# Two transformer blocks with a delta net: fewer PSUM banks per pair step, earlier l2 steps and table loads, raw output gates

## The diff under test

It has five parts. The two pair products of the 16-token chunk share one bank, so a head's pairs take three chain banks. The last l2 step of k (`stk2`) stands at another place in two of the orders, which puts it ahead of the decays in the event list of the first and the sixth head. `roots()` loads the table of Exp and Ln ahead of a wait: at the start, and while the last outputs of the first two feed-forwards are added. Unit 0 of the projection (the delta net's gates) takes the bank of a finished sum instead of one of the two projection banks. Output gate units 73 to 76 are copied raw out of PSUM; their four Sigmoids run together just before that of unit 77, and their multiplications follow then. Some semaphores are merged (`residual`, `branch`).

```diff
-            (30.4, "stq2"), (37, "l2k"), (40, "lnk"), (45.3, "stk0"), (45.9, "stk1"), (50, "stk2"),
+            (30.4, "stq2"), (37, "l2k"), (40, "lnk"), (45.3, "stk0"), (45.9, "stk1"), (45.9, "stk2"),
...
-           (27.17, "stq2"), (30.21, "l2k"), (30.71, "lnk"), (30.71, "stk0"), (33.94, "stk1"), (40.98, "stk2"))
+           (27.17, "stq2"), (30.21, "l2k"), (30.71, "lnk"), (30.71, "stk0"), (33.94, "stk1"), (38.5, "stk2"))
...
+    def roots(self):
+
+        if self.table != "exp":
             self.e.preload_act_table_set("natural_log_exp_and_others")
             self.table = "exp"
...
# Banks
+        self.of["p", split_of("w_proj", 0)] = (steps[0], last[steps[0]])
+        chain.last.update({2 * steps[0] + i: (s.dg_act, 2) for i in range(2)})
         self.project(r, s, 1)
         r.close(("p", split_of("w_proj", 1)))
-        r.use(("p", split_of("w_proj", 0)), s.dg_act, 2)
...
-            for i, v in enumerate((1, 4, 5, 8)):
+            for i, v in enumerate((1, 4, 8)):
                 chain.use((name, h, i), s.p_u, 8 * h + v)
...
# tensor, pairs
             for right in (kf, qf):
-                bank = ps[:, bank_of(("pair", h, i)), :]
+                at = n if i == 3 else 0
+                if i < 3:
+                    bank = ps[:, bank_of(("pair", h, i)), :]
...
-                    ins = e.matmul(bank[0:n, c * n:(c + 1) * n], kf[:, cc], right[:, cc], start=True, stop=True)
+                    ins = e.matmul(bank[0:n, at + c * n:at + (c + 1) * n], kf[:, cc], right[:, cc], start=True, stop=True)
...
# scalar, feed-forward
                 if p == 2 and n < 2 and k > 0:
+                    w.roots()
                     w.wait_ge(s.ff_add, added(n, p, k - 1))
...
     w.act(t.sc[:], sm("c", 0, 16), ACT.Silu, s.silu_c)
+    w.roots()
...
# scalar, output gates
+        elif u < 77:
+            w.copy(t.gate_raw[:, u - 73, :], src, s.k_raw)
         else:
             k = u - 73
-            if k >= 2:
+            for i in range(4 if k == 4 else 0):
+                w.act(t.gate_raw[:, i, :], t.gate_raw[:, i, :], ACT.Sigmoid, s.sig)
+            if k >= 6:
                 w.wait_ge(s.gated, gated(k - 2))
             w.act(t.sr[3 + k % 2][:, MS], src, ACT.Sigmoid, s.sig)
...
# vector, pairs
-            b, b2 = (in_chunks(ps[:, B.of["pair", h, 2 * i + j][0], :], n, C) for j in range(2))
+            b, b2 = (in_chunks(ps[:, B.of["pair", h, j][0], :] if i == 0 else ps[:, B.of["pair", h, 2][0], j * n:], n, C)
+                     for j in range(2))
...
-            w.wait_ge(s.p_pair, 4 * h + 2 * i + 1)
+            w.wait_ge(s.p_pair, 4 * h + 3 * i + 1)
...
# vector, output gates
-                gate(gating)
+                for u in {77: (73, 74, 75), 78: (76, 77, 78)}.get(gating, (gating,)):
+                    gate(u)
...
-            if ev[0] == "mm" and ev[3] == KT - 1 and ev[2] >= 73:
+            if ev[0] == "mm" and ev[3] == KT - 1 and ev[2] >= 77:
                 gating = ev[2]
```

More of the change, by code:

```diff
@@ L447, in then_inc, with act @@
         self.before = (sem, self.sent[sem.name])
-    def act(self, out, in_, func, sem, **kw):
-        if func in (ACT.Exp, ACT.Ln) and self.table != "exp":
+    def roots(self):
+        if self.table != "exp":
             self.e.preload_act_table_set("natural_log_exp_and_others")
             self.table = "exp"
+    def act(self, out, in_, func, sem, **kw):
+        if func in (ACT.Exp, ACT.Ln):
+            self.roots()
         elif func in (ACT.Silu, ACT.Sigmoid):
@@ L554, in __init__ @@
         self.w_mm, self.w_sub, self.w_exp, self.w_out = new("w_mm"), new("w_sub"), new("w_exp"), new("w_out")
-        self.pv, self.oc, self.oc_hi, self.oc_lo, self.sb_branch = (
-            new("pv"), new("oc"), new("oc_hi"), new("oc_lo"), new("sb_branch"))
+        self.pv, self.oc, self.oc_hi, self.oc_lo = (
+            new("pv"), new("oc"), new("oc_hi"), new("oc_lo"))
         self.sig, self.gated = new("sig"), new("gated")
-        self.mix_add, self.o2_add = new("mix_add"), new("o2_add")
+        self.residual = new("residual")
 class Mem:
@@ L694, in __init__ @@
         self.oc = mem.put("oc", [P, T2])
+        self.gate_raw = mem.put("gate_raw", [P, 4, TX])
         t = Mem(nc, z_at)
@@ L758 @@
 RAW_AT = {u: n + 1 for n, u in enumerate(ev[2] for ev in DELTA + STICK
-                                         if ev[0] == "mm" and ev[3] == 0 and 49 <= ev[2] < 73)}
+                                         if ev[0] == "mm" and ev[3] == 0 and 49 <= ev[2] < 77)}
 def gated(k):
@@ L868, in __init__ @@
         for k in range(KT):
-            r.use(("p", split_of("w_mix_out", k)), s.mix_add, 2 * k + 1)
+            r.use(("p", split_of("w_mix_out", k)), s.residual, 2 * k + 1)
             if k == 1:
@@ L904, in __init__ @@
         for k in range(KT):
-            r.use(("p", split_of("w_o2", k)), s.o2_add, k + 1)
+            r.use(("p", split_of("w_o2", k)), s.residual, 2 * KT + k + 1)
         self.ffn(r, s, 2)
@@ L934, in project @@
         h, i = divmod(u - 1, 6)
-        if u >= 73:
+        if u >= 77:
             taken = (s.sig, u - 72)
@@ L996, in stick @@
         if ev[0] == "branch":
-            r.use(("sb_branch", ev[1], ev[2]), s.sb_branch, KT * ev[1] + ev[2] + 1)
+            r.use(("sb_branch", ev[1], ev[2]), s.branch, KT * (NH + ev[1]) + ev[2] + 1)
             return
@@ L1886, in scalar @@
         highs(split_of("w_mix_out", k), split_of("w_mix_out", KT - 1))
-        w.wait_ge(s.mix_add, 2 * k + 2)
+        w.wait_ge(s.residual, 2 * k + 2)
         square(4, k, XV[:, k, :], f[1], tv)
@@ L2181, in scalar @@
                     w.wait_ge(s.oc_lo, NH)
+                    w.wait_ge(s.gated, gated(3))
                     e.dma_start(t.H3[:], h_spill).then_inc(s.h_back, 16)
@@ L2217, in scalar @@
         highs(split_of("w_o2", k) - 1, last)
-        w.wait_ge(s.o2_add, k + 1)
+        w.wait_ge(s.residual, 2 * KT + k + 1)
         square(7, k, t.H3[:, k, :], f[5], f[0:2])
@@ L2602, in vector @@
         w.tt(f[2], out[:, 0:512], f[5], ALU.mult, s.step)
-        w.tt(f[3], out[:, 512:1024], f[4], ALU.mult, s.mix_add)
+        w.tt(f[3], out[:, 512:1024], f[4], ALU.mult, s.residual)
         w.stt(XV[:, k, :], f[2], t.M[:, 5, k, 0:1], XV[:, k, :], ALU.mult, ALU.add, s.step)
-        w.stt(XV[:, k, :], f[3], t.M[:, 5, k, 0:1], XV[:, k, :], ALU.mult, ALU.add, s.mix_add)
+        w.stt(XV[:, k, :], f[3], t.M[:, 5, k, 0:1], XV[:, k, :], ALU.mult, ALU.add, s.residual)
     lows(split_of("w_in2", 1) - PARTS, last)
@@ L2882, in stick_branch @@
         if h == 0:
-            w.ts(a, b, 1.0, None, ALU.mult, None, s.sb_branch)
+            w.ts(a, b, 1.0, None, ALU.mult, None, s.branch)
         else:
-            w.tt(a, a, b, ALU.add, s.sb_branch)
+            w.tt(a, a, b, ALU.add, s.branch)
     def gate(u):
@@ L2890, in gate @@
         w.wait_ge(s.sig, k + 1)
-        w.tt(a, a, t.sr[3 + k % 2][:, MS], ALU.mult, s.gated)
+        w.tt(a, a, t.gate_raw[:, k, :] if k < 4 else t.sr[3 + k % 2][:, MS], ALU.mult, s.gated)
         if k >= 8:
@@ L2946, in vector @@
         w.wait_ge(s.product, DONE[m])
-        w.tt(t.H3[:, k, :], t.H3[:, k, :], pair(ps, B.of["p", m][0])[:, 0:TX], ALU.add, s.o2_add)
+        w.tt(t.H3[:, k, :], t.H3[:, k, :], pair(ps, B.of["p", m][0])[:, 0:TX], ALU.add, s.residual)
         if k >= 4:
```

## The program it belongs to

```python
def gated_delta_rule(q, k, v, g, beta):          # per chunk of tokens, 8 heads
    decay = jnp.exp(jnp.where(incl, g[..., :, None] - g[..., None, :], -jnp.inf))
    kb = k * beta[..., None]
    lower = jnp.where(strict, jnp.einsum('nbhid,nbhjd->nbhij', kb, k) * decay, 0.0)
    ...
    sol = lax.linalg.triangular_solve(eye + lower, rhs, left_side=True, lower=True)
    attn = jnp.einsum('nbhid,nbhjd->nbhij', q, k) * decay
    def step(S, xs):
        v_new = u_c - jnp.einsum('bhcd,bhde->bhce', w_c, S)
        o = jnp.einsum('bhcd,bhde->bhce', qd_c, S) + jnp.einsum('bhij,bhje->bhie', attn_c, v_new)
        S = S * gl_c[..., None, None] + jnp.einsum('bhcd,bhce->bhde', kd_c, v_new)
        return S, o

def hybrid_mixer(hn, w_in, ...):
    proj = hn @ w_in
    ...
    q = l2norm(heads(jax.nn.silu(causal_depthwise_conv(dq, conv_q)), DN_DK))
    k = l2norm(heads(jax.nn.silu(causal_depthwise_conv(dk, conv_k)), DN_DK))
    g = -jnp.exp(a_log) * jax.nn.softplus(da + dt_bias)
    ...
    merged = jax.nn.sigmoid(gate_dn) * (o_dn @ w_branch_dn) + jax.nn.sigmoid(gate_sb) * (o_sb @ w_branch_sb)
    return merged @ w_out
```

## Where the time went without the edit

| what | value |
| --- | --- |
| median of 3 executions | 2872.82 us (2866.63 to 2873.36) |
| profiled execution, span | 2863.3 us |
| TensorE (PE) busy | 2792.1 us, 98% |
| VectorE (DVE) busy | 1489.5 us, 52% |
| ScalarE (ACT) busy | 1141.4 us, 40% |
| GpSimd (POOL) busy | 515.0 us, 18% |
| chain that ended last, by engine | PE 87%; ACT 6%; DVE 5%; issue 1%; DMA 1% |

### Profiler output for the unedited kernel

How to read it: one execution, slowest core, us unless ns; L and a number is a source line. 1 busy time by engine, 2 the same in 40 slices (tenths; PEclk the granted TensorE clock), 3 DMA queues, 4 the chain that set the end, 5 groups by cost and what they waited for, 6 DMA issues and landing times.

```text
span 2863.3 us, 37055 instructions
## 1 busy us (share of the span) xinstructions
PE 2792.1 (98%) x14453; PEld 2234.9 (78%) x14453; DVE 1489.5 (52%) x2096; ACT 1141.4 (40%) x1699; POOL 515.0 (18%) x297
## 2 busy tenths in 40 slices
PE   8999999999999999998899999998999999999999
PEld 4888888866656688887888888887868877788887
DVE  6734434257546633335754656554367765653443
ACT  4221212224444432223655555554476663432221
POOL 0000000023111100002444434344332223100000
PEclk9999999999999999999999999999999999999999
DMA  6422323143102333322211212111211112332232
GB/s 234 154 75 87 115 67 107 53 142 117 37 30 91 124 96 90 95 93 99 79 53 45 65 55 62 51 52 45 67 67 60 60 53 99 96 103 91 94 97 81
DMA packets 69871, 241.77 MB, mean 84 GB/s; under 512 B 8218, under 2 KB 8346, under 8 KB 69314
## 3 DMA queue, kind: packets, MB, share of 16 engines
q1 hardware_dynamic: 62032, 221.28, 24.1%
q10 hardware_dynamic: 7666, 18.13, 1.9%
HBM read 232.74 MB, written 6.64 MB: 84 GB/s over the span
## 4 chain that ended last, share of the span: by engine, by line
PE 87%; ACT 6%; DVE 5%; issue 1%; DMA 1%; POOL 0%; ACTq 0%; DVEq 0%; SPq 0%; POOLq 0%
PE ps L1091 61%; PE ps L1475 3%; PE ps L1281 2%; PE ps L1576 2%; PE ps L1250 2%; PE ps L1372 2%; PE ps L1412 1%; PE ps L1268 1%; PE ps L1121 1%; PE ps L1302 1%; PE ps L1404 1%; ACT w_hi L456 1%; ACT r L456 1%; DVE f_t L474 1%; PE ps L1259 1%
## 5 line engine op out<-in xcount | busy, mean ns | idle before, releaser
L1091 PE MATMUL ps<-Nh,w_hi 128*128 128x512 f32 (+1 forms) x1808 | 660.8, 366 | 12.6 <-DVE Nl L463 6.2
L1091 PE MATMUL ps<-Nl,w_hi 128*128 128x512 f32 (+1 forms) x1808 | 630.9, 349 | 0.0
L1091 PE MATMUL ps<-Nh,w_lo 128*128 128x512 f32 (+1 forms) x1808 | 629.1, 348 | 0.0
L456 ACT ACTIVATE w_hi<-w_raw 128x1024 fp32r<-128x1024 f32 (+1 forms) x352 | 368.1, 1046 | 637.9 <-PE ps L1091 523.7
L463 POOL TENSOR_TENSOR w_lo<-w_raw,w_hi 128x1024 fp32r<-128x1024 f32 x125 | 308.8, 2470 | 750.3 <-ACT w_hi L456 746.3
L463 DVE TENSOR_TENSOR w_lo<-w_raw,w_hi 128x1024 fp32r<-128x1024 f32 (+1 forms) x227 | 281.8, 1241 | 257.0 <-ACT w_hi L456 247.3
L1091 PEld LDWEIGHTS ps<-Nh,w_hi 128*128 128x128 f32 x1808 | 343.3, 190 | 83.2 <-issue 33.3
L1091 PEld LDWEIGHTS ps<-Nl,w_hi 128*128 128x128 f32 x1808 | 343.6, 190 | 50.3 <-issue 5.6
L1091 PEld LDWEIGHTS ps<-Nh,w_lo 128*128 128x128 f32 x1808 | 343.4, 190 | 44.0
L1091 PE MATMUL ps<-x1h,w_hi 128*128 128x512 f32 (+1 forms) x784 | 272.2, 347 | 3.5 <-DVE x1l L474 1.8
L1091 PE MATMUL ps<-x1l,w_hi 128*128 128x512 f32 (+1 forms) x784 | 266.6, 340 | 0.0
(11 more groups left out here) (350 smaller groups left out, 4730.6 us busy)
## 6 DMA issues: line engine op xcount, KB each, us to landing
w_raw<-in_w_in SPq DMA_DIRECT2D x132, 512.0 KB, 3.5
w_raw<-in_w_proj SPq DMA_DIRECT2D x89, 512.0 KB, 3.5
w_raw<-in_w_ada SPq DMA_DIRECT2D x52, 512.0 KB, 4.2
w_raw<-in_w_out SPq DMA_DIRECT2D x48, 448.0 KB, 3.3
w_raw<-in_w_out SPq DMA_DIRECT2D x24, 512.0 KB, 3.5
w_raw<-in_w_mix_in SPq DMA_DIRECT2D x19, 512.0 KB, 3.5
w_raw<-in_w_bdn SPq DMA_DIRECT2D x16, 512.0 KB, 3.5
w_raw<-in_w_mix_out SPq DMA_DIRECT2D x8, 512.0 KB, 3.5
```

What stands on the lines that cost most here:

```text
L456: self.then_inc(self.e.activation(out, in_, func, **kw), sem)
L1091: ins = e.matmul(out[:, 512 * j:512 * j + n], a[:, kk, :], x[:, kk, c0:c0 + n], start=k == 0 and p == 0, stop=k == nt - 1 and p == 2)
```

## Forecast, written ahead of the run

The prediction took TensorE to bound the kernel, leaving only its idle time and slow clock to win. Its terms, 8 + 6 + 7 + 1.5 + 2 - 3 = 21.5 us, took 2872.8 to 2851 us, range 2838 to 2865.

## On the chip

Run time stayed within half a per cent, down by 0.23%.

Over 20 executions each, the changed kernel takes 2863.38 us (2860.35 to 2868.99) and the kernel before 2870.32 us (2864.88 to 2876.90). The ratio is 0.9977, with a 95% interval of 0.9968 to 0.9985: about 7 us faster, a third of the 21.5 us that were forecast. The profiled spans differ by 4.0 us only (2863.3 and 2859.3), because the profiled execution of before lay near the fast end of its runs. Stages are therefore compared by the distance between two events of one trace. Every ratio here compares fast executions alone, and so can differ a little from the ratio of the medians beside it.

A forecast was written before the change was run, and what follows sets the result against it.

The forecast's parts named there:

- TensorE bounds the kernel, and only idle time and slow clock can be won: Whole kernel: TensorE is busy 2792.1 of 2863.3 us; the change can win only its idle time and the slow clock following.
- The shared bank: Delta net: small pair product's six waits (8.5 us) for ScalarE's copy of V go, with slow clock; 8 us gain counted.
- The last l2 step ahead of the decays: Delta net: two waits for this step, 8.5 us, go, partly replaced by waiting for V; 6 us gain with the clock.
- the prediction's strongest rival: Waits only move to V and the turn, clock falls as before, Sigmoids delay head 7's weights: 2876 us; chance of slower 0.03.
- Raw gates at the start of stick-breaking attention: Before the softplus, where TensorE waits 5.3 us: ScalarE's six table loads, 7.7 us, leave the path; 7 us gain.
- The low clock of 0.53: Start of stick-breaking attention: TensorE waits 5.3 us for the softplus and the clock falls to 0.53; within the 7 us gain.
- The burst of Sigmoids: Four Sigmoids of about 0.65 us run ahead of unit 77's, whose bank a branch product needs: minus 3 us.
- The hoisted table load: Behind the sum at 1337.70: the load is on the path and is hoisted, 1.3 us, perhaps twice; 1.5 us in the sum.
- Unit 0 in the sum's bank: At the first conv input: TensorE's 2.0 us wait is removed; 2 us gain.

## Review

### Why the prediction was right in its sign and wrong in its size

The main cause of the measured outcome is the bank that the two pair products of the 16-token chunk share. With that part alone in the kernel before, the time fell from 2871.6 to 2864.9 us (ratio 0.9976, 0.9963 to 0.9990); with the whole change it fell by the ratio 0.9977 (0.9968 to 0.9985). The rest of the change adds up to nothing that these runs can tell from zero. The forecast was a gain of 21.5 us, with a chance of 0.86 for more than 0.3%; the measured 7 us are 0.23%.

- **TensorE bounds the kernel, and only idle time and slow clock can be won.** This agrees with the traces: its busy time is 2792.1 us before and 2790.1 us after.
- **The shared bank, forecast at 8 us.** Right in mechanism and near in size, with 6.7 us by the difference of the medians. In a steady head the small pair product's wait for ScalarE's copy of V, 1.77 us, is gone, and 1.19 us stand at the turn, for VectorE's small pair steps, as forecast. Over all traces, slow clock followed 7 of 8 such old waits within 5 us, and none of 24 new ones within 40 us; the period of a head fell by 1.9 us, of which 0.5 us are idle time. In three of the six traces with the shared bank slow clock still came once or twice, about 50 us behind the turn, for a reason that no run shows.
- **The last l2 step ahead of the decays, forecast at 6 us.** This step failed. The prediction saw that V was copied late behind ScalarE's queue, and still credited most of the removed wait. With this part alone in the kernel before, the ratio was 1.0001 (0.9987 to 1.0016), and undoing it in the changed kernel measured 2861.9 us where the whole change has 2863.4 us. In the first place the product with V waited 4.4 us instead; in the second the turn waited 3.5 and 1.8 us for the solve's first steps on VectorE. The 8.5 us of waits that left one line came back at the next two. Round the second place the delta net even took 94.1 to 98.6 us in the five traces with the earlier step, against 93.1 to 93.4 us in the three without. That waits only move to V and to the turn was part of the prediction's strongest rival; for this step it came true.
- **Raw gates at the start of stick-breaking attention (the first four output gates copied unprocessed out of PSUM), forecast at 7 us.** This step failed most. The prediction took six table loads of 1.28 us from ScalarE and booked them as TensorE's gain. Only four of them lie ahead of the softplus product where TensorE waits, and the row of that wait named VectorE as its releaser. The stretch from the first tile to the softplus product went from 35.5 us (2088.73 to 2124.19) to 34.9 us. With three VectorE steps of 2.1 us left out of the norm before it, the wait fell from 4.2 to 2.2 us, which shows that VectorE's chain ends it. Of ScalarE's 5.1 us of loads, 3.1 came back as new idle time in which ScalarE waits for TensorE, at four places of that stretch (0.88, 1.12, 0.38 and 0.74 us); the rest is time by which ScalarE is ahead of VectorE. The low clock of 0.53 that the prediction read there stands in a window in which TensorE was busy for only 0.81 of 5 us, so most of it cost nothing; behind it the clock was 0.78 for 5 us.
- **The burst of Sigmoids, forecast at minus 3 us.** About right in size: a new wait of 2.8 us, and a granted clock of 0.96 in the 40 us window behind it. Its mechanism was only half right. The burst was said to hold the bank of unit 77, the first gate behind it, but with that gate served first the wait stayed at 2.8 us, because ScalarE runs without a gap to the Sigmoid of unit 78. Gain and loss of the raw gates together are a loss where the forecast had a gain of 4 us: the stage was 3.0 us shorter in the trace with them undone, and the median 1.5 us lower.
- **The hoisted table load, forecast at 1.5 us.** Right where it can be read: the wait behind the sum went from 6.18 to 4.90 us, the 1.28 us of the load.
- **Unit 0 in the sum's bank, forecast at 2 us.** The 2.0 us wait is gone, but the transpose of the gates then waits 1.2 us for VectorE. From the end of the sum's wait to the first pair products it takes 49.8 to 50.8 us in the five traces with this part and 49.9, 51.9 and 52.3 us in the three without it. What it wins, between nothing and 2 us, stays open.

In sum, 14.5 us lie between the forecast gain of 21.5 us and the measured 7 us, and by these readings 12.5 of them lie in the two failed steps: 6 us for the l2 step and 6.5 us for the start of stick-breaking attention (7 forecast, 0.5 found in the trace).

### What to carry to other kernels

An in-order engine that no longer waits at one instruction reaches the next one earlier. Credit a removed wait only up to the next wait, and read from the timeline when that one's releaser finishes. Take a saving on one engine as a gain only if that engine, and not the one the row names, ends the wait. A small cut of a wait can be worth more than its length when the granted clock stops falling behind it: here 0.5 us less idle time made a head 1.9 us shorter. When steps are left out to find a limit, look also at what the engine waits for then: another chain may be just behind.

### What the runs showed of the hardware

A VectorE step was stretched when it started inside a GpSimd one. In the changed kernel GpSimd's low part of a weight tile runs from 2108.53 us:

```profile
2108.53 2.55 POOL L468 TENSOR_TENSOR w_lo<-w_raw,w_hi 128x1024 fp32r<-128x1024 f32 x1 [10.36 <-ACT w_hi L461]
```

and the VectorE step that starts in it takes 2.77 us, where the same step elsewhere takes 0.77:

```profile
2108.12 0.71 DVE L479 SCALAR_TENSOR_TENSOR sr<-sr,sr 128x528 f32<-128x528 f32 x1
2108.87 2.77 DVE L479 SCALAR_TENSOR_TENSOR sbf<-sbf,small,sr 128x528 f32<-128x528 f32 x1
2111.74 0.58 DVE L479 SCALAR_TENSOR_TENSOR SP<-Z,SP 128x400 f32<-128x400 f32 x1
```

In the kernel before, one such hit fell on a gate's multiplication (2.10 us at 2103.31), which nothing on TensorE's path waited for, and one on a softplus step (2.31 us at 2118.29). With the raw gates those multiplications had moved away, and both hits (2.79 us at 2092.84 and this one) fell on the norm's last step, which the scores and the softplus wait for. The first hit stands there in all four traces with raw gates and in none of the four without. Behind the first of them TensorE has a wait for the scores that the kernel before lacks:

```profile
2095.68 1.13 PE L1535 MATMUL ps<-sbf 128*128 128x512 f32 x2 [1.04 <-DVE sbf L479]
```

The Trainium skill, in "SBUF — State Buffer", section "Who interferes with whom", says that a VectorE instruction with two SBUF inputs contends with a GpSimd instruction that reads SBUF, that the lock on the shared ports is exclusive, and that issue order decides who blocks. By that rule the trace agrees: VectorE's step starts later, at 2108.87 against 2108.53 us, and ends at 2111.64 us, 0.56 us after GpSimd's at 2111.08 us. How much the moved hits took from the gain at the start is read from the timeline alone; no run isolated it.

A table load of ScalarE takes 1.28 us, and the next activation begins at once (load at 2098.87, activation at 2100.17 in the kernel before). The Trainium skill, in "ScalarE: Activation LUTs", section "What ACT_TABLE_LOAD costs", gives about 1283 ns for the load and puts a drain of about 1380 ns beside it. The first figure agrees with this trace; the second does not show in it.
